# Half-passes run in periods of two attention jobs: both score sets, the weighings of the former two, then the units of both

**Profiler page.** One profiled execution on the slowest core, in us unless ns is written; L12 is line 12 of the kernel. 1 busy time (PEld: TensorE's weight loads), 2 busy tenths in 40 slices (PEclk: granted clock), 3 DMA queues, 4 the chain that ended last, 5 costly groups with the idle time before them and its releaser, 6 DMA issues.

```text
span 2682.4 us, 58262 instructions; the slowest of 8 cores (2664.8 to 2682.4 us)
## 1 busy us (share of the span) xinstructions
PE 2461.4 (92%) x20298; PEld 1315.2 (49%) x20298; DVE 1178.2 (44%) x2186; ACT 1195.5 (45%) x2237; POOL 787.2 (29%) x873
## 2 busy tenths in 40 slices
PE   5859999999999999999989967999898899999898
PEld 1535554555555555555555533444453345555443
DVE  1454644554446446455454452322226632332233
ACT  2665454454554544545545532454212235544422
POOL 2233332332233233322422424233104311222133
PEclk9879999999999999999999988999999999999899
DMA  9644245243443452453332547565402330331433
GB/s 234 131 142 73 61 79 76 61 105 43 80 92 41 92 75 64 81 78 76 89 40 72 114 86 134 153 192 185 52 1 25 43 50 1 68 64 30 102 132 129
DMA packets 357340, 231.00 MB, mean 86 GB/s; under 512 B 190598, under 2 KB 329998, under 8 KB 355003
## 3 DMA queue, kind: packets, MB, share of 16 engines
q1 hardware_dynamic: 242628, 184.56, 24.0%
q0 software_dynamic: 114432, 42.71, 17.2%
HBM read 205.70 MB, written 64.46 MB: 101 GB/s over the span
## 4 chain that ended last, share of the span: by engine, by line
PE 68%; DVE 9%; issue 7%; ACT 4%; DMA 4%; SPq 3%; POOL 3%; another core or an unknown queue 0%; DVEq 0%; PEld 0%; ACTq 0%; PEldq 0%; POOLq 0%
PE pair L502 18%; PE pair L740 7%; PE pair L516 5%; PE pair L1811 4%; PE pair L2561 4%; PE pair L2210 4%; PE pair L1941 3%; DVE pair L963 3%; PE pair L613 3%; PE pair L587 2%; PE pair L2203 2%; PE pair L2217 2%; PE pair L550 2%; SPq L1345 2%; DVE tconv L984 1%
## 5 line engine op out<-in xcount | busy, mean ns | idle before, releaser
L963 DVE SCALAR_TENSOR_TENSOR pair<-T,pair 128x512 f32<-128x512 bf16 x704 | 453.0, 690 | 374.8 <-PE pair L587 355.6
L817 ACT ACTIVATE pT<-pair 128x1024 bf16<-128x1024 f32 x352 | 360.6, 1024 | 534.3 <-DVE pair L963 523.8
L502 PE MATMUL pair<-hT,w 128*128 128x512 bf16 x2048 | 489.5, 383 | 26.8 <-ACT V L797 10.7
L502 PEld LDWEIGHTS pair<-hT,w 128*128 128x128 bf16 x2048 | 183.6, 98 | 241.6 <-issue 49.8
L516 PE MATMUL pair<-w,hT 128*128 128x256 bf16 x2048 | 248.9, 276 | 8.8 <-DVE tconv L988 3.4
L740 PE MATMUL pair<-hT,yt 128*128 128x512 bf16 x1024 | 228.1, 383 | 8.1 <-DMA yt<-Ysc 7.6
L502 PE MATMUL pair<-hT,wg 128*128 128x512 bf16 x1024 | 230.4, 382 | 0.0
L516 PEld LDWEIGHTS pair<-w,hT 128*128 128x128 bf16 x2048 | 193.6, 99 | 45.5 <-issue 15.0
L613 PE MATMUL pair<-pT,V 128*64 128x64 bf16 (+3 forms) x3328 | 144.5, 215 | 38.1 <-ACT pT L817 22.5
L740 PEld LDWEIGHTS pair<-hT,yt 128*128 128x128 bf16 x1024 | 99.1, 98 | 130.5 <-issue 15.4
L502 PEld LDWEIGHTS pair<-hT,wg 128*128 128x128 bf16 x1024 | 97.7, 98 | 123.7 <-issue 14.0
(11 more groups left out here) (296 smaller groups left out, 3705.6 us busy)
## 6 DMA issues: line engine op xcount, KB each, us to landing
V<-VN SPq DMA_DIRECT2D x32, 512.0 KB, 5.9
yt<-Ysc SPq DMA_DIRECT2D x16, 1024.0 KB, 5.7
xbuf<-xp SPq DMA_DIRECT2D x32, 512.0 KB, 5.4
V<-xp SPq DMA_DIRECT2D x24, 512.0 KB, 8.3
w<-w_in_e POOLq DMA_DIRECT2D x48, 256.0 KB, 9.0
awq<-ada_w_o SPq DMA_DIRECT2D x24, 512.0 KB, 5.2
awp<-ada_w_e SPq DMA_DIRECT2D x4, 2048.0 KB, 12.7
VN<-V SPq DMA_DIRECT2D x16, 512.0 KB, 3.4
```

The source lines that it names most:

```text
L502: i = e.matmul(p[:, :], lhsT=W[:, k, c0:c0 + 128], rhs=hT[:, k, t0:t0 + 512], start=k == 0, stop=k == 7)
L817: e.activation(out=l.pT[J % 3].rearrange("p h n -> p (h n)"), in_=pair[J % 2][:, :], func=AF.Exp).then_inc(*l.exp.up(J))
L963: i = e.scalar_tensor_tensor(out=v, in0=t, scalar=float(SLOPES[2 * g + hh] * DIL[kind[1]]), in1=v, op0=ALU.mult, op1=ALU.add)
```

**Starting point.**

| what | value |
|---|---|
| time, median of 3 | 2661.06 us |
| profiled execution, its own time | 2683.91 us |
| its span on the slowest core (core 4) | 2682.4 us |
| granted TensorE clock by core | 0.968 to 0.974 |
| TensorE busy (PE) | 2461.4 us, 92% |
| DVE / ACT / POOL busy | 44% / 45% / 29% |
| PE, DVE, ACT busy in 1100 to 1300 us | 193.1, 108.4, 102.6 of 200 us |
| in 300 to 1600 us, PE idle ahead of a weighing, for an exponential (L817) | 23.8 us in 14 waits |
| in 300 to 1600 us, PE idle ahead of a projection, for ACT's or DVE's release of a bank | about 21 us |

**Computes.**

```python
z = h @ w_in
bg, cg, xv, ga, q, k, v, gb = split_cols(z, [W_A, W_A, W_A, W_A, W_B, W_B, W_B, W_B])
u = cg * xv
y_a = bg * (cb + sum(ext[:, j:j + L] * cw[j] for j in range(3))) * silu(ga)   # ext: u with 2 earlier rows
# attention, three patterns (window, dilation) = (128,1), (512,4), (2048,16), 16 heads of 64
for w, d in DIL_PATTERNS:
    s = einsum('bnirhd,bnjrhd->bnrhij', q, k_with_previous_block) + alibi_bias   # masked outside the window
    p = exp(s - max(s)); l = sum(p)
    o = einsum('bnrhij,bnjrhd->bnirhd', p, v_with_previous_block) / l
out = combine_patterns(outs, lses)          # softmax over the patterns' log-sums
y_b = out * silu(gb)
x = x + gate * (concatenate([y_a, y_b]) @ w_out)
```

**Patch.** Each engine's loop over single steps s becomes a loop over periods p2 of two jobs. TensorE does the scores of jobs 2 p2 and 2 p2 + 1, then the weighings of the former two, then the units of both slots. ACT does both exponentials, then the finals that fall due, then the units; DVE both biases, the finals, the units; before, ACT's final stood ahead of the step's exponential. The first job of a residue, if its number is odd, is weighed one period later than its partner. DVE's decode piece "den" now follows the slot of "o". Buffers and banks stay as they are.

```diff
--- before.py
+++ after.py
@@ -430,14 +430,15 @@
         n = njobs(h)
         return " ".join(slots[len(slots) * s // n:len(slots) * (s + 1) // n]).split()
 
-    def pvs_at(h, s):
-        out = []
-        for x in (s - 2, s - 1):
-            if 0 <= x < njobs(h):
-                late_one = job_of(h, x)[2] and x > 0
-                if (x == s - 2) == late_one:
-                    out.append(x)
-        return out
+    def pvs_at(h, p2):
+        n, k = njobs(h), len(tiles_of(h))
+        def at(x):
+            return x // 2 + (2 if x % 2 and x % k == 0 else 1)
+        return [x for x in range(n) if at(x) == p2]
+
+    def final_at(h, p2):
+        k = len(tiles_of(h))
+        return [r4 for r4 in range(4) if k * (r4 + 1) - 1 in pvs_at(h, p2)]
 
     def blocks(h, kind, r4):
         kc, v3 = l.kT[h % 3], l.V3[h % 3]
@@ -706,20 +707,23 @@
                 z(h // 2, "g")
                 z(h // 2, "c")
             n = njobs(h)
-            for s in range(n + 1):
-                if s < n:
-                    scores(h, s)
-                    for u in units_at(h, s):
-                        unit(h, u)
+            for p2 in range(n // 2 + 1):
+                if 2 * p2 < n:
+                    scores(h, 2 * p2)
+                    scores(h, 2 * p2 + 1)
                 elif h < NH - 1:
                     proj(h + 1, "ga", 0)
                     proj(h + 1, "ga", 1)
-                for x in pvs_at(h, s):
+                for x in pvs_at(h, p2):
                     weigh(h, x)
-                if h % 2 and s in TAIL:
-                    tail(h // 2, TAIL[s])
-                if (h, s) in PIECES:
-                    piece(PIECES.index((h, s)))
+                for s in (2 * p2, 2 * p2 + 1):
+                    if s < n:
+                        for u in units_at(h, s):
+                            unit(h, u)
+                    if h % 2 and s in TAIL:
+                        tail(h // 2, TAIL[s])
+                    if (h, s) in PIECES:
+                        piece(PIECES.index((h, s)))
             if h % 2 == 0:
                 if h == 0:
                     e.wait_ge(*f.ha.at("s"))
@@ -887,17 +891,18 @@
                 z(h // 2, "c")
             e.activation(out=l.dum, in_=eps_t, func=AF.Ln)
             n = njobs(h)
-            k = len(tiles_of(h))
-            for s in range(n + 1):
-                if s >= k + 1 and (s - 1) % k == 0:
-                    final(4 * h + (s - 1) // k - 1)
-                if s < n:
-                    expo(h, s)
-                    for u in units_at(h, s):
-                        unit(h, u)
-                if h % 2 and s in TAIL:
-                    tail(h // 2, TAIL[s])
-            final(4 * h + 3)
+            for p2 in range(n // 2 + 1):
+                if 2 * p2 < n:
+                    expo(h, 2 * p2)
+                    expo(h, 2 * p2 + 1)
+                for r4 in final_at(h, p2):
+                    final(4 * h + r4)
+                for s in (2 * p2, 2 * p2 + 1):
+                    if s < n:
+                        for u in units_at(h, s):
+                            unit(h, u)
+                    if h % 2 and s in TAIL:
+                        tail(h // 2, TAIL[s])
             if h % 2 == 0:
                 z(h // 2, "q")
         stage_end(e, l.sga_d.at(), l.rec_d.at(), l.t_act.at(), l.z_act.at(), l.exp.at())
@@ -1107,22 +1112,22 @@
         e.wait_ge(*l.tab_in.at())
         for h in range(NH):
             n = njobs(h)
-            k = len(tiles_of(h))
-            for s in range(n + 1):
-                if h % 2 and TAIL.get(s) == "den":
-                    tail(h // 2, "den")
-                if s < n:
-                    bias(h, s)
-                if s >= k + 1 and (s - 1) % k == 0:
-                    final(4 * h + (s - 1) // k - 1)
-                if s < n:
-                    for u in units_at(h, s):
-                        unit(h, u)
-                if h % 2 and s in TAIL and TAIL[s] != "den":
-                    tail(h // 2, TAIL[s])
-                if (h, s) in PIECES:
-                    piece(PIECES.index((h, s)))
-            final(4 * h + 3)
+            for p2 in range(n // 2 + 1):
+                if 2 * p2 < n:
+                    bias(h, 2 * p2)
+                    bias(h, 2 * p2 + 1)
+                for r4 in final_at(h, p2):
+                    final(4 * h + r4)
+                for s in (2 * p2, 2 * p2 + 1):
+                    if s < n:
+                        for u in units_at(h, s):
+                            unit(h, u)
+                    if h % 2 and TAIL.get(s) == "o":
+                        tail(h // 2, "den")
+                    elif h % 2 and s in TAIL and TAIL[s] != "den":
+                        tail(h // 2, TAIL[s])
+                    if (h, s) in PIECES:
+                        piece(PIECES.index((h, s)))
         stage_end(e, l.kt_d.at(), l.on_d.at(), l.bg_d.at(), l.t_dve.at(), l.am.at())
 
     def l_pool(e):
@@ -1251,16 +1256,15 @@
                 e.tensor_scalar(out=l.V2p, in0=l.V2[(h - 1) % 2][:, 3, :, :], scalar1=cst["late"][:, 0:1], scalar2=None, op0=ALU.mult)
                 e.tensor_scalar(out=l.V1p, in0=l.V1[(h - 1) % 2][:, 15, :], scalar1=cst["late"][:, 0:1], scalar2=None, op0=ALU.mult).then_inc(*l.vp.up(h))
             n = njobs(h)
-            k = len(tiles_of(h))
-            for s in range(n + 1):
-                if s < n:
-                    for u in units_at(h, s):
-                        unit(h, u)
-                if h % 2 and s == 4 and h < NH - 1:
-                    loadg(h // 2 + 1)
-                if s >= k + 1 and (s - 1) % k == 0:
-                    final(4 * h + (s - 1) // k - 1)
-            final(4 * h + 3)
+            for p2 in range(n // 2 + 1):
+                for s in (2 * p2, 2 * p2 + 1):
+                    if s < n:
+                        for u in units_at(h, s):
+                            unit(h, u)
+                    if h % 2 and s == 4 and h < NH - 1:
+                        loadg(h // 2 + 1)
+                for r4 in final_at(h, p2):
+                    final(4 * h + r4)
         stage_end(e, l.one.at(), l.yb_d.at(), l.ya.at())
 
     def l_sp(e):
@@ -1426,13 +1430,13 @@
             if h % 2 == 0:
                 tail_in(h // 2)
             n = njobs(h)
-            k = len(tiles_of(h))
-            for s in range(n + 1):
+            for s in range(n + 2):
                 if s < n:
                     for u in units_at(h, s):
                         unit(h, u)
-                if s >= k + 1 and (s - 1) % k == 0:
-                    final(4 * h + (s - 1) // k - 1)
+                if s % 2:
+                    for r4 in final_at(h, s // 2):
+                        final(4 * h + r4)
                 if h % 2 and s in TAIL:
                     tail(h // 2, TAIL[s])
                 if h == NH - 1 and s == 6:
```

**Effect.** Change in run time: +3.8%.

| kernel | time, us | ratio to before, 95% interval |
|---|---|---|
| before | 2661.06 (5 runs) | 1 |
| changed | 2771.32 (5 runs) | 1.0383, 1.0318 to 1.0447 |

What follows compares the result with a forecast made beforehand. The prediction took TensorE's order of work and its gaps to bound the attention and projection part of layer 0. Some 50 us gained from borders and 40 us lost to new waits gave 2650 us, within 2615 to 2695 us.

Steps and rivals of the forecast that it cites:

- Where the time bounds: Layer 0's attention and projection part, some 1450 us: TensorE, 95 to 97% busy, sets the end by its order and gaps.
- The gain of merged borders: TensorE's half-pass periods: fewer borders between kinds of matmul save 0.3 us a period, some 50 us over 176 periods.
- the price of the finals: Periods with a normalisation: ACT's late logarithm and exponential delay DVE's product and projection banks, losing 1 to 3 us there.
- all new waits: Half-passes: waits at normalisations, plus a little at decode pieces, cost 5 us per two half-passes, 40 us in all.
- The rival named beforehand: Six-tile half-passes: DVE falls behind, second scores wait 0.5 us in 176 periods, 2735 us; slower by over 2% given 0.09.

**Why the prediction was wrong.**

The kernel became 110 us slower (2661.06 to 2771.32 us, ratio 1.0383), where 2650 us and most likely no difference of 2% had been forecast.

**The main cause.** A final is the step that closes each of the four groups of attention jobs in a half-pass, 64 in all. ACT's two operations of it (the logarithm of the denominators and its exponential, 0.59 and 0.63 us) had stood ahead of a step's single exponential; the change put them behind both exponentials of a period. The denominators lay ready some 2.5 us before ACT took them up. DVE, which has to multiply by the result, stood still until then, with filled projection banks and the next biases behind it in its queue: 2.6 us at each of the first three finals of a half-pass (0.1 to 0.5 us before the change) and 8.7 us at the last (7.4 us), 263.8 us in all against 131.6 us. With nothing changed but these two operations moved ahead of both exponentials, the kernel took 2679.20 us, 1.0023 times before, and its even half-passes 84.9 us instead of 91.7 us (before: 84.7 us). With the product made independent of ACT's result (and the normalisation left out) it took 2670.06 us. Moved only halfway, between the two exponentials, it gave back about half: 2719.39 us, and 88.1 us an even half-pass. By the Trainium skill (Trainium Architecture — The Big Picture, "Inside one NeuronCore") each engine has its own stream of instructions, and engines meet only at semaphores; this trace agrees, with 2.55 us in which DVE waited at one semaphore while a bank of turned keys that only it could empty had been full for over 1 us when the wait began.

**Where the time bounds.** That TensorE's order and its gaps set the end in the half-passes held: 82 of the 87 us more on core 3 lay there, and in the first fifteen half-passes TensorE's waits grew by 110 us while the rest of its time fell by 27 us.

**The gain of merged borders.** It was put at 50 us (0.3 us in each of 176 periods). It is real, and a little smaller. Two sets of scores take 0.64 us instead of 0.73 us, two weighings 0.92 us instead of 1.04 us, and two units 3.61 us instead of 3.70 us. Without TensorE's waits an even half-pass takes 81.5 us with the final first against 83.9 us before, and an odd one 88.0 us against 91.4 us on average. That is 40 us in fourteen half-passes on core 3; the first one takes the same (100.6 and 100.8 us). The Trainium skill says (TensorEngine Tiling (Array Packing), "Key Properties") that a change of tiling mode drains TensorE. The borders between projections of 128x128 and scores or weighings with 64 rows or columns are such changes, and the 0.1 us saved at each is in line with it, though no run here separates a drain from the rest of a border.

**The step that failed: the price of the finals.** The mechanism had been named: ACT's two operations behind both exponentials, DVE not free of the product before 6.3 us into the period (the trace shows 6.5 us, 1049.68 to 1056.23 us), and 1 to 3 us lost at such a period. But all new waits were then put at 5 us for two half-passes, 40 us in all. Two half-passes hold eight finals, so 1 to 3 us at each would already have made 8 to 24 us; the sum used a smaller number without a reason. Measured, moving ACT's part of the final takes 6.8 us from most even half-passes and about 5.8 us from an odd one, 12.6 us for two or 1.6 us a final, and it brings the end of the half-passes on core 3 from 1675.9 to 1585.8 us, 90 us. Two consequences were left out. First, the product is also what the next residue's first weighing waits for: 41.9 us on core 3, 4.1 us before. Second, a late product makes the next biases, both next exponentials and so ACT's copy of cg (one of the projections) late; TensorE's waits for that copy rose from 9.2 to 27.3 us. The wait that was seen, for DVE's copy of the turned keys, is 26.0 us in all, up to 3.4 us at a time and 2.8 us in an odd half-pass on average.

**What became of the gain.** With the final first, TensorE still waits 3.5 us in an even half-pass against 0.8 us in most before, ahead of projections, 1.9 us of it for ACT's copy of cg. That uses up the 2.4 us of borders there. The odd half-passes keep the gain: their waits are 6.1 us on average as before, and they take 94.2 us against 97.5 us. The first half-pass loses 8.6 us (137.7 against 129.1 us), nearly all of it waits. The time of the kernel is that of before within 0.3%. The waits that remain do not come from two slots of units in a row: with the product free of ACT, even half-passes had 3.5 us of waits with the units together and 3.7 us with the units spread. What does cause them no run isolates.

**The rival named beforehand.** That the scores would wait for the second exponential in most periods, to 2735 us, did not happen: these waits were 18.4 us in 13 times in the changed kernel, one of them 9.4 us. DVE, put at about 80% busy in the periods of an odd half-pass, was busy for 54% of one that took 99.5 us. The time went past 2735 us for another reason. And spreading the units on TensorE again, with the finals left late, gave nothing back: 2777.99 us.

**What stays open.** Core 3 explains 87 of the 110 us. The time is the slowest core's, and in the profiled execution cores 0 and 1 ran a later stage, in 2200 to 2300 us, at a granted clock of 0.80, where the other six had 1.00, with the same work; no run isolates that. Nor does one isolate why the first half-pass became 17 us longer, of which 8.5 us came back with the final first. On core 3 the half-passes with the final first end 8 us earlier than before (1585.8 against 1594.0 us), though the kernel's time is 0.2% longer; the profiled execution of before was a long one (2683.91 us), so these two traces can't tell where that difference lies.

**What to carry to other kernels.**

When work is batched on several in-order engines, look for the short operations that hand a result to another engine, and put each where its input becomes ready, not behind the whole batch; here 1.2 us of ACT's work in the wrong place, 64 times, cost some 90 us. Price a late hand-over by every waiter: the engine that stops in front of it, what stands behind in that engine's queue, and the buffer that it releases to the next group. Moving the waiting operation on the receiving engine mostly moved the loss (from 2771.32 to 2758.03 us); moving the producing one removed it (2679.20 us). And when a loss per event has been estimated, count the events before adding it up.

**What the runs showed of the hardware.**

The cores' granted clock can part in one stage without a difference of program: in 2200 to 2300 us cores 0 and 1 of the changed kernel had 0.80 and the other six had 1.00, and the stage that holds line 1944 took 176.9 us on core 1 and 160.4 us on core 3, though TensorE was busy for 99% of 2000 to 2100 us and for 84.5% and 82.5% of 2100 to 2200 us on the two. Otherwise the even half-passes after the first repeated to within 0.4 us on core 3 (91.7 us in five of seven, 91.9 and 92.1 us in the others), so that a half-pass is a finer measure of such a change than the time of the whole kernel.
